# Decode selection spread over the first attention tasks, window keys scored beside the projections, S5 steps set one tile apart

## The chip, the core and the metric

The program runs on one core of a Trainium2 chip. The metric is the device time of one execution in microseconds, the median of repeated runs. The core has a matmul engine (PE, with its weight loads as PEld), a vector engine (DVE), a scalar engine (ACT), GpSimd (POOL) and a sync engine (SP) that does nothing but issue transfers and read registers. Each engine runs its own instructions in the order in which they are written, and waits on semaphores for the others.

## What is computed

One inference step of a single layer for two groups of tokens with shared weights: a prompt of 512 tokens and 8 decode sequences of one token, each with 2048 cached positions in 16 pages of 128. After an RMSNorm the input projection gives queries, keys and values of three branches, branch gates, 512 S5 channels and merge gates. Attention has three branches: over compressed blocks, over selected blocks of 64 (16 of 33, chosen by the compressed branch's probabilities), and over a window of 512:

```python
s = jnp.einsum('bqghd,bngd->bqghn', q, kc) * scale
p = masked_softmax(s, (c_end[None, :] <= qpos[:, None])[None, :, None, None, :])
imp = p.sum(axis=3)
...
imp_sel = cs[..., hi] - cs[..., lo]
...
_, idx = lax.top_k(score, k_sel)
...
s = jnp.einsum('bqghd,bqgksd->bqghks', q, k_g) * scale      # selected blocks
...
s = jnp.einsum('bqghd,bwgd->bqghw', q, kw) * scale           # window
...
return g[..., 0:1] * o_cmp + g[..., 1:2] * o_slc + g[..., 2:3] * o_win
```

Beside it runs S5, a diagonal complex state space with 64 states per 16 channels; a gated merge, an output projection and an MLP of width 4096 follow.

## The kernel before

Every engine's instructions are written out by hand in one block per engine. Five stretches follow each other.

**Projections.** `UNITS` is a hand-written list of PE units. A `gemm` unit is one tile of 128 output channels for all 520 tokens (16 matmuls, line 1863). Its two PSUM banks alternate between two pairs, and a unit may start when ACT has emptied the pair used two units earlier (`open_pair`, semaphore `pair_free`). The S5 work stands among them: `chunk_ends(ii)` (line 1970) gives DVE the inputs of one of four scans, `y` units (lines 1937 to 1939) use its result, and `st` transposes the final states. `ENDS_BEHIND` says after which unit each `chunk_ends` comes. During the key and value tiles, `key_scores(k)` (line 1987) multiplies the decode queries with the raw cached keys of the selected branch, 8 pages per unit, in 32 matmuls of 32x32 weights and 256 columns; `KEYS_BEHIND` places its 16 units. DVE transposes each unit's keys first (line 1445), SP and POOL each load half of its pages into seven buffers, of which the last three are used in turn.

**Compression.** `layer1`, `layer2` and their evacuations compress the cached and the new keys and values (lines 2032 to 2043), with the prompt's compressed scores between.

**Decode selection.** After the last compression unit come, on an otherwise empty PE: the decode scores against compressed keys (line 2062), transposes of the window's cached keys from the slabs `winrows (0, bh)` with their score products (`key_t`, `key_s`, lines 1840 and 2114), the block sums (2128), DVE's ranking of 33 block scores by 32x33x33 comparisons (1605 to 1610), the expansion of the chosen blocks to a mask (2135 to 2137), DVE's masking and maxima of 2048 scores (`selected`, lines 1578 and 1581), ACT's exponentials (1127, 1130), normalisation (1627, 1635), and PE transposes of all probabilities (`head_probs`, line 2082).

**Attention tasks.** 48 tasks of the prompt (`TASKS`; tasks 0 to 7 have one key tile per query tile, 8 to 15 two, 16 to 31 three, 32 to 47 four). In step n PE does `scores(n)` (2144), `probs(n-2)` (1840, transposes) and `values(n-3)` (2176, 2181); DVE masks and takes the maximum (1650, 1652), the reciprocal (1657), scales half of the probabilities (636) and copies half of the transposes (1670); ACT does the exponential (1152), the other copies (1161) and the output copy (1166); POOL scales the other half. `V_AT` places twelve decode steps at n = 1, 5, 9, ... 45: for each half of the batch one `own` step (2195, 2198), one `win` step and four `page` steps (2206), which multiply decode probabilities with cached values.

**The rest.** S5's GLU (`U_GLU`), the merge, the output projection and the MLP (line 2268).

SP works through `PLAN`, a list of slabs of 2 MB that rotate through `NS` = 3 slots: the slab n waits until slab n-3 has been used (`slab_used`). A `winrows` slab is 4 transfers, a `vpage` slab is 16 transfers of 128 KB, each behind a register load of its page number (lines 751 to 756).

Of the kernel before, what the change touches and what calls it, by code (L numbers as in the profile page):

```python
# [6 lines left out]
ALU = mybir.AluOpType  # L7
# [6 lines left out]
P = 128  # L14
# [49 lines left out]
CO_HSUMT = CO_HSUM + 32  # L64
CO_BM = CO_HSUMT + P
# [7 lines left out]
CO_HSUMT2 = CO_PERM + P  # L73
CO_PERMT = CO_HSUMT2 + P
CO_BM2 = CO_PERMT + P
CO_ALL = CO_BM2 + NB


def shape_constants():
# [9 lines left out]
    c[:, CO_HSUM:CO_HSUM + 32] = i[:, None] // HPG == np.arange(32)[None, :]  # L89
    c[:32, CO_HSUMT:CO_HSUMT + P] = i[None, :] // HPG == np.arange(32)[:, None]  # L90
    c[:, CO_BM:CO_BM + NB] = i[:, None] // NH == np.arange(NB)[None, :]
# [8 lines left out]
    c[:32, CO_HSUMT2:CO_HSUMT2 + P] = (NG * (i // HPG % NB) + i // 32)[None, :] == np.arange(32)[:, None]  # L100
    c[:, CO_BM2:CO_BM2 + NB] = i[:, None] // HPG % NB == np.arange(NB)[None, :]
    j = np.arange(NSEL)
    tie = np.broadcast_to((j[None, :] < j[:, None]).astype(np.float32), (32, NSEL, NSEL)).copy()
    return c, tie
# [9 lines left out]
def stream_plan():  # L114
# [9 lines left out]
    plan += [("winrows", (0, bh), 4, 0) for bh in range(2)]  # L124
# [26 lines left out]
def projection_units():  # L151
# [8 lines left out]
            ("y", 2), q_units[2], q_units[3], ("y", 3), ("st",)]  # L160
    prev = None
    for c in range(3):
        for m in range(4):
            rest.append(("gemm", ("win", (C_KV + KVW * c, 512)), m, P, ("kv", c, m)))
            if prev is not None:
                rest.append(("tr", *prev))
            prev = (c, m)
# [10 lines left out]
def label(unit):  # L178
# [12 lines left out]
KEYS_BEHIND = {("kv", 0, 1): (0, 1), ("tr", 0, 1): (2,), ("tr", 0, 2): (3,), ("tr", 0, 3): (4, 5), ("tr", 1, 0): (6,),  # L191
               ("tr", 1, 1): (7,), ("tr", 1, 2): (8, 9), ("tr", 1, 3): (10,), ("tr", 2, 0): (11,),
               ("tr", 2, 1): (12, 13), ("tr", 2, 2): (14,), ("tr", 2, 3): (15,)}
# [3 lines left out]
def build(nc, a):  # L197
    with ExitStack() as ctx:
# [116 lines left out]
        sw_read = sem("sw_read")  # L315
# [4 lines left out]
        xt_full = sem("xt_full")  # L320
        xt_ready = sem("xt_ready")
        xt_used = sem("xt_used")
# [14 lines left out]
        s_full = sem("s_full")  # L337
# [94 lines left out]
        XT = QO[:, 6224:8272].rearrange("p (s c) -> p s c", s=4)  # L432
# [7 lines left out]
        kcT = R[:, 5216:5216 + 8 * 2 * (NC + 2)].rearrange("p (b q n) -> p b q n", b=8, q=2)  # L440
# [3 lines left out]
        SA = QO[:, 4160:6209]  # L444
        SAT = SA[:, 0:2048].rearrange("p (x a t) -> p a x t", a=4, t=32)
        SW = R[:, 13921:14434]
        SC = R[:, 14434:14563]
        IMP = R[0:32, 14564:14697]
        SSEL = R[0:32, 14700:14733]
        SELX = R[:, 14740:14773]  # L450
        GDN = R[:, 14774:14776]
        CMPB = R[0:32, 9824:10913].rearrange("p (j i) -> p j i", j=NSEL)
        CMPA = R[0:32, 10913:12002].rearrange("p (j i) -> p j i", j=NSEL)
        MORE = R[:, 12002:12002 + CO_ALL - CO_N]
        PERM, HSUMT2, PERMT = (MORE[:, c - CO_N:c - CO_N + P] for c in (CO_PERM, CO_HSUMT2, CO_PERMT))
        BM2 = MORE[:, CO_BM2 - CO_N:CO_ALL - CO_N]
        TIE = R[0:32, 12400:13489].rearrange("p (j i) -> p j i", j=NSEL)
        GH = R[:, 13500:13548]
# [12 lines left out]
        PCF = [R[:, c:c + 512].rearrange("p (h n) -> p h n", n=32) for c in (15968, 16796, 17308, 3072)]  # L471
# [95 lines left out]
        def key_count(k):  # L567
            return 64 if k < 4 else 64 * ((k - 4) // 3 + 1)

# [35 lines left out]
        KR = [(2 * jj + bh, p) for bh in range(2) for p in range(2) for jj in range(4)]  # L605

# [6 lines left out]
        R_SE, R_IMP = 1, 4  # L613
        CS_K = 5
        PT_BANK = (0, 1, 2, 3, 5, 6, 7, 5, 6, 7)
# [35 lines left out]
        def _(sp):  # L651
# [40 lines left out]
            def key_loads(*units):  # L692

                sp.wait_ge(pages_in, 16)
                for k in units:
                    wait_key_buffer(sp, k)
                    for x in range(0, 8, 2):
                        at = 8 * k + x
# [4 lines left out]
            for n, (kind, arg, count, _) in enumerate(PLAN):  # L703
# [7 lines left out]
                if kind == "win":  # L711
# [13 lines left out]
                    if arg[0] == C_GN:  # L725
                        key_loads(10, 11, 12, 13)
# [8 lines left out]
                elif kind == "cmp":  # L735
# [6 lines left out]
                    key_loads(14, 15)  # L742
                elif kind == "winrows":
                    kv, bh = arg
                    dst = S.rearrange("p (b g c) -> p b g c", b=4, g=4)
                    for b4 in range(4):
                        src = a["state_kv_win"][4 * bh + b4 if kv else 2 * b4 + bh].rearrange("(g t) k x d -> t k g (x d)", t=P)[:, kv]
                        sp.dma_start(dst[:, b4], src).then_inc(done, 16)
# [45 lines left out]
        def _(pool):  # L794
# [67 lines left out]
            for k in range(NKU):  # L862
                wait_key_buffer(pool, k)
                for x in range(1, 8, 2):
                    at = 8 * k + x
# [13 lines left out]
            pool.wait_ge(xt_used, len(KR))  # L879
# [39 lines left out]
        def _(act):  # L919
# [65 lines left out]
            for u, unit in enumerate(UNITS):  # L985
# [3 lines left out]
                if kind == "gemm" and unit[4][0] != "gn":  # L989
# [10 lines left out]
                    else:  # L1000
                        dst = zst[:, to[2] % 2, :]
# [5 lines left out]
                elif kind == "tr":  # L1007
# [15 lines left out]
                    nkv += 1  # L1023
                    continue
# [52 lines left out]

            act.wait_ge(k_done, NKU)
            act.wait_ge(s5_store, 32)
# [9 lines left out]

            def xt_evac(r, w):  # L1090
                act.wait_ge(xt_full, r + 1)
                if r >= 4:
                    act.wait_ge(xt_used, r - 3)
                bank = 6 + r % 2
                nc.scalar.activation(XT[:, r % 4, 0:w], PS[:, bank, 0:w], ACT.Copy).then_inc(xt_ready, 1)

# [1270 lines left out]
```

## Time and profile before

| what | us |
|---|---|
| median of 3 runs (lowest, highest) | 1380.7 (1379.45, 1381.42) |
| the profiled execution's own time | 1380.93 |
| its span in the trace | 1378.5 |
| projections with S5, to the first compression unit | 306 |
| compression, to its last product | 147 |
| decode selection, to the second task's scores | 46 |
| attention tasks | 185 |
| GLU, merge, MLP and end | 694 |

Between the span and the profiled execution's own time lie 2.4 us. In a row of the time line, "x" counts the records, of which a matmul with 32-bit data has two, and the square bracket is the engine's idle time just before the row and what ended it. PEclk is the granted clock as a share of the full one.

### The profile page before, as it was taken

The numbers are of one execution on the slowest core, as the hardware profiler recorded it, in microseconds if no ns is written. First come the engines' busy times: TensorE is split into PE (matmuls) and PEld (weight loads), VectorE is DVE, ScalarE is ACT, GpSimd is POOL, SyncE is SP. The second block draws the span as 40 slices with busy tenths as digits, with TensorE's granted clock in tenths as the row PEclk, the third lists the DMA queues.
The fourth block names the chain that finished last, engine by engine and source line by source line (L and its number), as shares of the span: only waits on it lengthen the run. The fifth ranks groups of instructions, "written<-read, shape, count | busy, mean of one in ns | idle before, by whom it ended". The sixth has DMA issues, their size and how long they took to land.

```text
span 1378.5 us, 20620 instructions
## 1 busy us (share of the span) xinstructions
PE 1255.7 (91%) x7760; PEld 1020.2 (74%) x7760; DVE 830.2 (60%) x1369; ACT 302.0 (22%) x831; POOL 356.2 (26%) x422
## 2 busy tenths in 40 slices
PE   6999899999999668889999999995999999999996
PEld 5878776668887445555678888784888888888885
DVE  6779332227888467776775545657565465467445
ACT  3363311120010345555410111114000000000012
POOL 5942324312220012222211111110111112413542
PEclk9999999999999879999999999996999999999998
DMA  9333445547667323433554222412113123132101
GB/s 227 72 110 115 147 110 167 159 154 258 237 242 259 93 76 113 129 102 118 157 238 125 70 83 85 176 62 76 62 62 122 61 73 111 62 109 75 62 0 62
DMA packets 124050, 166.15 MB, mean 121 GB/s; under 512 B 38512, under 2 KB 92448, under 8 KB 119600
## 3 DMA queue, kind: packets, MB, share of 16 engines
q1 hardware_dynamic: 105488, 104.73, 24.4%
q0 software_dynamic: 8080, 50.58, 10.3%
q10 hardware_dynamic: 10384, 9.53, 2.1%
q8 instruction: 62, 1.02, 0.3%
q14 instruction: 36, 0.29, 0.1%
HBM read 159.34 MB, written 13.84 MB: 126 GB/s over the span
## 4 chain that ended last, share of the span: by engine, by line
PE 79%; DVE 10%; ACT 6%; issue 4%; another core or an unknown queue 1%; DMA 0%; POOL 0%; DVEq 0%; ACTq 0%; PEldq 0%; POOLq 0%
PE PS L2268 43%; PE PS L1863 11%; PE PS L2032 9%; PE PS L1840 4%; PE PS L1987 2%; ACT R L1152 2%; DVE small L1652 2%; PE PS L2176 2%; PE PS L2144 2%; PE PS L2206 1%; DVE PS L1650 1%; ACT R L1161 1%; ACT KVU L1051 1%; DVE hT L1255 1%
## 5 line engine op out<-in xcount | busy, mean ns | idle before, releaser
L1863 PE MATMUL PS<-hT,stream 128*128 128x260 f32 (+1 forms) x800 | 188.6, 397 | 7.7 <-ACT KVU L1053 4.1
L1863 PEld LDWEIGHTS PS<-hT,stream 128*128 128x128 f32 (+1 forms) x800 | 154.4, 195 | 40.1 <-issue 4.5
L2268 PE MATMUL PS<-R,stream 128*128 128x260 f32 x720 | 168.9, 383 | 2.5 <-PE PS L2268 2.5
L2268 PEld LDWEIGHTS PS<-R,stream 128*128 128x128 f32 x720 | 135.7, 190 | 25.8 <-issue 5.5
L2268 PE MATMUL PS<-R 128*128 128x260 f32 x576 | 130.8, 383 | 3.3 <-DVE R L1815 2.1
L2032 PE MATMUL PS<-R 128*128 128x256 f32 (+1 forms) x544 | 121.6, 383 | 5.2 <-DVE R L1493 2.4
L2268 PEld LDWEIGHTS PS<-R 128*128 128x128 f32 x576 | 109.3, 190 | 21.1 <-DVE R L1815 2.5
L2268 PE MATMUL PS<-R,QO 128*128 128x260 f32 x544 | 123.6, 383 | 1.4 <-DVE QO L1696 1.4
L1770 DVE TENSOR_TENSOR R<-PS,R 128x260 f32<-128x260 f32 x100 | 42.6, 426 | 126.2 <-PE PS L2268 125.5
L2032 PEld LDWEIGHTS PS<-R 128*128 128x128 f32 x544 | 101.8, 196 | 22.2 <-issue 5.8
L2268 PEld LDWEIGHTS PS<-R,QO 128*128 128x128 f32 x544 | 103.3, 190 | 17.6 <-DVE QO L1696 1.8
L1770 DVE TENSOR_TENSOR KVU<-PS,KVU 128x260 f32<-128x260 f32 x92 | 39.1, 426 | 101.3 <-PE PS L2268 90.8
L2268 PE MATMUL PS<-hT,stream 128*128 128x260 f32 x384 | 94.8, 390 | 3.8 <-PE PS L2268 3.2
L1840 PEld LDWEIGHTS PS<-consts,R 128*128 128x128 f32 (+1 forms) x424 | 48.1, 146 | 56.6 <-ACT R L1161 41.9
L1493 DVE STREAM_TRANSPOSE R<-stream 128x2048 f32<-128x2048 f32 (+1 forms) x34 | 75.2, 2233 | 20.8 <-PE PS L1987 9.8
L636 POOL TENSOR_SCALAR R<-R,small 128x128 f32<-128x128 f32 (+3 forms) x64 | 48.3, 758 | 151.3 <-DVE small L1657 151.3
L2268 PEld LDWEIGHTS PS<-hT,stream 128*128 128x128 f32 x384 | 73.1, 193 | 18.9 <-issue 7.0
L1840 PE MATMUL PS<-consts,R 128*128 128x128 f32 (+1 forms) x424 | 62.8, 291 | 26.4 <-ACT R L1161 22.2
L1152 ACT ACTIVATE R<-PS,small 128x128 f32<-128x128 f32 (+3 forms) x128 | 66.0, 524 | 86.1 <-DVE small L1652 66.0
L866 POOL DMA_INDIRECT R<-in_cache_kv_slc,row_kv x56 | 53.4, 953 | 119.1 <-DVE R L1445 53.0
L1445 DVE STREAM_TRANSPOSE R<-R 128x2048 f32<-128x2048 f32 x14 | 31.9, 2299 | 86.4 <-PE PS L1987 86.4
L1205 ACT ACTIVATE R<-PS 128x260 f32<-128x260 f32 x56 | 21.4, 386 | 270.5 <-PE PS L2268 270.5
(419 smaller groups left out, 1942.2 us busy)
## 6 DMA issues: line engine op xcount, KB each, us to landing
stream<-in_cache_kv_slc SPq DMA_DIRECT2D x128, 128.0 KB
stream<-in_w_mlp_up SPq DMA_DIRECT2D x8, 2048.0 KB
stream<-in_w_mlp_down SPq DMA_DIRECT2D x8, 2048.0 KB
stream<-in_w_in SPq DMA_DIRECT2D x4, 2048.0 KB
stream<-in_state_kv_win SPq DMA_DIRECT2D x16, 512.0 KB
stream<-in_w_in SPq DMA_DIRECT2D x8, 1024.0 KB
out_kv_win_sample<-in_state_kv_win POOLq DMA_DIRECT2D x1, 8176.0 KB, 43.3
R<-in_cache_kv_slc SPq DMA_DIRECT2D x56, 128.0 KB
```

The costliest lines, as they stand in the source:

```text
L636: return eng.tensor_scalar(S, S, ainv[:, k:k + 1], gtm[:, t, col:col + 1], ALU.mult, ALU.mult)
L866: pool.indirect_dma_start(key_pages(k)[:, x, :], None, slc_rows, bass.IndirectOffsetOnAxis(ap=row_kv[:, at:at + 1], axis=0)).then_inc(keys ...
L1152: ins = nc.scalar.activation(PP[:, n % 2, j, c0:c0 + P * (t + 1)], score_block(n, j, c0), ACT.Exp, bias=amx[:, k:k + 1], accum_out=asm[:, ...
L1445: V.transpose(KT[k % 2], KL[key_buffer(k)]).then_inc(kt_ready, 1)
L1493: V.transpose(ROWST[:, w % 3, 0:256 * ns].rearrange("p (s x) -> p s x", x=256), slab(s)[:, 0:512 * ns].rearrange("p (s k x) -> p k s x", k ...
L1652: V.reduce_max(amx[:, k:k + 2 * nx], S[:, :, 0:P * (t + 1)], AX, negate=True).then_inc(as_max, 1)
L1770: V.tensor_tensor(to, product_of(w, i), other, ALU.add).then_inc(pr_added, 1)
L1840: return nc.tensor.transpose(out, in_, ident[0:rows, 0:rows])
L1863: ins = M(pair(u)[0:w, hf, 0:HALF], lhs[k], rhs[k][:, HALF * hf:HALF * hf + HALF], start=(k == 0), stop=(k == n - 1))
L1987: ins = M(PS[32 * g:32 * g + 32, 4 + a4, cols], QM[rows, 256 * b + c0:256 * b + c0 + 32], keys[rows, :, c0:c0 + 32], start=(k == 0 and dh ...
L2032: ins = M(out, w1c[:, kind, x, :], rhs, start=(x == 0), stop=(x == 7))
L2268: ins = M(product_of(w, i), lhs[:, k, :], rhs[:, k, :], start=(k == 0), stop=(k == nk - 1))
```

## The change

- `winrows (0, bh)` slabs leave the plan. The window's cached keys become four more units of `key_scores` ahead of the sixteen (`NWU` = 4), each with two sequences' keys: 64 matmuls of 32x32 weights and 128 columns. SP alone loads them, in two transfers per unit. The page units, now numbers 4 to 19, all go through the three buffers in turn. ACT copies the window scores out of PSUM after the fourth unit (`sw_ready`), for which the first page unit waits. `KEYS_BEHIND` is set anew.
- `chunk_ends(0)` goes from behind `h0` to behind `q 7`, and `st` from behind `y 3` to behind the first key/value tile, whose evacuation now waits for `hs_ready`.
- `key_t`, `key_s` and `xt_evac` go. The rest of the selection is cut into pieces: `selection(n)` on DVE stands at the end of the steps n = 0, 3, 5, 7, 8, 9, 10 and 11, `selection_products(n)` on PE in steps 2 and 6, two exponentials on ACT in steps 8 and 10, and `head_probs` of six of the ten groups in steps 14 to 19 (`PROBS_AT`). Everything of it in PSUM lies in bank 4.
- The ranking compares 9x33 pairs on 128 partitions in place of 33x33 on 32.
- The twelve decode steps move to n = 20, 21, 23, 25, 28, 31, 32, 33, 36, 39, 42 and 45.
- The branch gates' product moves into the compression stretch; constants and buffers are laid out anew.

```diff
-ENDS_BEHIND = [("h0",), ("q", 4), ("y", 0), ("y", 1)]
+ENDS_BEHIND = [("q", 7), ("q", 4), ("y", 0), ("y", 1)]
...
-NKU = 2 * NB
+NWU = NB // 2
+NKU = NWU + 2 * NB
...
+                    if k < NWU:
+                        for b2 in range(2):
+                            src = a["state_kv_win"][2 * k + b2].rearrange("(g t) k x d -> t k g (x d)", t=P)[:, 0]
+                            sp.dma_start(key_pages(k)[:, 4 * b2:4 * b2 + 4, :], src).then_inc(keys_sp[k], 16)
+                        continue
...
+        N_PC, N_IMP, N_SEL, N_SELX, N_MASK, N_SWE, N_SAE, N_SWP, N_SAP = 0, 2, 5, 6, 7, 8, 10, 10, 11
+        PROBS_AT = {14: 8, 15: 4, 16: 5, 17: 6, 18: 7, 19: 9}
...
-        V_AT = {1 + 4 * i: step for i, step in enumerate(V_STEPS)}
+        V_AT = dict(zip((20, 21, 23, 25, 28, 31, 32, 33, 36, 39, 42, 45), V_STEPS))
...
+                if n == N_MASK + 1:
+                    selected(0)
+                    selected(1)
+                if n == N_MASK + 2:
+                    selected(2)
+                    selected(3)
+                    V.reduce_max(dmx[:, 1:2], pmx, AX, negate=True).then_inc(samax, 1)
+                if n == N_SWP:
+                    dve.wait_ge(sexp, 1)
...
+                if n == N_SAP:
+                    dve.wait_ge(saexp, 1)
...
-            for r in range(len(KR) + 1):
-                if r < len(KR):
-                    key_t(r)
-                if r % 4 == 1 and r >= 5 or r == len(KR):
-                    key_s((r - 1) // 4 * 4 - (4 if r < len(KR) else 0))
-                if r == R_IMP:
-
+            def selection_products(n):
+
+                if n == N_IMP:
                     pe.wait_ge(pc_ready, 1)
...
+                selection_products(n)
+                if n in PROBS_AT:
+                    head_probs(PROBS_AT[n])
+                if n == min(V_AT):
+                    pe.wait_ge(pt_ready, 10)
                 if n in V_AT:
                     decode_values(*V_AT[n])
```

PE behind the last compression unit, before. Line 1840 is a transpose, 2062 the decode scores, 2114 the window's scores; the exponentials, `head_probs` and tasks come only after these:

```order
L2062 MATMUL PS<-R 32x129 x16
L2064 MATMUL PS<-small,consts 128x48
L1840 MATMUL PS<-consts,stream 128x128 x20
L2128 MATMUL PS<-R,consts 32x127
L1840 MATMUL PS<-consts,stream 128x128 x4
L2114 MATMUL PS<-QO,R 32x512 x4
L1840 MATMUL PS<-consts,stream 128x128 x16
L2114 MATMUL PS<-QO,R 32x512 x4
```

The same place now. Line 2099 is the decode scores, 2148 the tasks' scores, 2134 the block sums:

```order
L2099 MATMUL PS<-QO,R 32x129 x16
L1866 MATMUL PS<-consts,QO 128x128 x16
L2148 MATMUL PS<-KVU,QO 128x128 x12
L1866 MATMUL PS<-consts,R 128x128 x4
L2134 MATMUL PS<-R,consts 128x127
L2148 MATMUL PS<-KVU,QO 128x128 x4
L1866 MATMUL PS<-consts,R 128x128 x4
L2180 MATMUL PS<-R,KVU 64x256 x2
```

The 64 transposes of window keys and their 16 products are gone from here, and the tasks' scores follow 16 transposes behind the decode scores.

DVE at the steps 7 to 9 of the tasks, before (1650 mask, 1652 maximum, 1657 reciprocal, 636 scaling, 1670 copy):

```order
L1652 TENSOR_REDUCE small<-PS 128x4
L1657 RECIPROCAL small<-small 128x4
L636 TENSOR_SCALAR R<-R,small 128x128 x2
L1670 COPY R<-PS 128x2x128
L1650 TENSOR_TENSOR PS<-PS,consts 128x4x128
```

The same now, in step 8 (1675 mask, 1677 maximum, 1682 reciprocal, 632 scaling, 1695 copy, 1589 and 1592 `selected`):

```order
L1677 TENSOR_REDUCE small<-PS 128x4
L1682 RECIPROCAL small<-small 128x4
L632 TENSOR_SCALAR R<-R,small 128x128 x2
L1695 COPY R<-PS 128x2x128
L1589 TENSOR_TENSOR R<-R 128x512
L1592 TENSOR_REDUCE small<-R 128x1
L1589 TENSOR_TENSOR R<-R 128x512
L1592 TENSOR_REDUCE small<-R 128x1
L1675 TENSOR_TENSOR PS<-PS,consts 128x4x128
```

Four instructions of the selection stand between the copy of one task and the mask of the next.

PE among tasks 26 to 34 now (2210 a `win` or `page` step, 2199 and 2202 an `own` step, 2180 and 2185 values); before, one step stood in every fourth task:

```order
L2210 MATMUL PS<-stream,R 16x256 x16
L2148 MATMUL PS<-KVU,QO 128x512 x2
L1866 MATMUL PS<-consts,R 128x128 x6
L2180 MATMUL PS<-R,KVU 64x128 x6
L2199 MATMUL PS<-kvs,R 16x256 x8
L2202 MATMUL PS<-R 16x256 x4
L2148 MATMUL PS<-KVU,QO 128x512 x2
L1866 MATMUL PS<-consts,R 128x128 x6
L2180 MATMUL PS<-R,KVU 64x128 x6
L2185 MATMUL PS<-R 64x128 x2
L2210 MATMUL PS<-stream,R 16x256 x16
```

The twelve steps, all behind task 19, stand at two to three tasks' distance.

## Rows read from the trace of the kernel before

**Rows 1.** The page, busy shares and the chain that ended last.

```profile
PE 1255.7 (91%) x7760; PEld 1020.2 (74%) x7760; DVE 830.2 (60%) x1369; ACT 302.0 (22%) x831; POOL 356.2 (26%) x422
...
PE 79%; DVE 10%; ACT 6%; issue 4%; another core or an unknown queue 1%; DMA 0%; POOL 0%; DVEq 0%; ACTq 0%; PEldq 0%; POOLq 0%
```

**Rows 2.** Windows: length, busy us (instructions) by engine, PEclk, DMA share, GB/s.

```profile
452.00:504.00 52.00, 34.28 (x261) 24.65 (x260) 28.29 (x64) 22.16 (x53) 4.12 (x9) 0.76 0.30 88
...
517.00:552.00 35.00, 28.15 (x256) 17.87 (x257) 25.08 (x49) 18.76 (x76) 9.15 (x16) 0.95 0.38 114
```

**Rows 3.** Time line, PE in the selection and first tasks.

```profile
455.10 1.95 PE L2062 MATMUL PS<-R 128*32 128x129 f32 x32 [1.54 <-DVE R L1561]
...
491.08 6.12 PE L2082 MATMUL PS<-R,QO 128*128 128x128 f32 x32 [10.17 <-DVE R L1629]
...
498.89 0.72 PE L2144 MATMUL PS<-KVU,QO 64*128 64x128 f32 x8 [0.62 <-ACT R L1139]
...
503.27 1.23 PE L2144 MATMUL PS<-KVU,QO 64*128 64x128 f32 x8
```

**Rows 4.** Time line, DVE and ACT at the selection's start.

```profile
456.25 0.67 DVE L1520 TENSOR_TENSOR R<-R,small 128x496 f32<-128x496 f32 x1
...
458.31 0.27 DVE L1589 TENSOR_REDUCE small<-R 128x1 f32<-128x127 f32 x1
...
459.57 0.60 ACT L1095 ACTIVATE QO<-PS 128x512 f32<-128x512 f32 x1 [0.17 <-PE PS L1840]
460.18 1.28 ACT L1122 ACT_TABLE_LOAD   x1
461.48 0.40 ACT L1122 ACTIVATE R<-R,small 128x127 f32<-128x127 f32 x1
```

**Rows 5.** Time line, PE in the attention tasks and at their end.

```profile
573.09 0.92 PE L2144 MATMUL PS<-KVU,QO 64*128 64x384 f32 x4
...
580.86 0.92 PE L2144 MATMUL PS<-KVU,QO 64*128 64x384 f32 x4
...
586.78 0.92 PE L2144 MATMUL PS<-KVU,QO 64*128 64x384 f32 x4
...
668.94 1.92 PE L2206 MATMUL PS<-stream,R 128*16 128x256 f32 x32
...
684.05 14.29 PE L1863 MATMUL PS<-KVU,stream 128*128 128x260 f32 x64
```

**Rows 6.** Time line, DVE's selection work and one wait in the tasks.

```profile
464.60 1.28 DVE L1605 TENSOR_TENSOR R<-R 32x1089 f32<-32x1089 f32 x1
...
480.78 0.69 DVE L1578 TENSOR_TENSOR QO<-QO,R 128x512 f32<-128x512 f32 x1
...
489.27 1.29 DVE L1627 TENSOR_SCALAR QO<-QO,small 128x2049 f32<-128x2049 f32 x1
...
523.10 0.70 DVE L1650 TENSOR_TENSOR PS<-PS,consts 128x512 f32<-128x512 f32 x1 [1.11 <-PE PS L2144]
```

**Rows 7.** SP: time line of slab issues, then its waits (total, times, longest).

```profile
517.12 35.65 SPq L755 DMA_DIRECT2D stream<-in_cache_kv_slc  x32
552.81 2.08 SPq L748 DMA_DIRECT2D stream<-in_state_kv_win  x4
...
SPq L754 <- PE PS L2206: 30.2, 3, 13.4
```

**Rows 8.** Time line, PE in the projections.

```profile
160.38 15.98 PE L1863 MATMUL PS<-hT,stream 128*128 128x260 f32 x64 [4.13 <-ACT KVU L1053]
...
187.23 1.50 PE L1987 MATMUL PS<-R 32*32 32x256 f32 x64
...
221.80 2.08 PE L1987 MATMUL PS<-R 32*32 32x256 f32 x34 [1.52 <-issue]
...
301.83 1.76 PE L1955 MATMUL PS<-R 128*64 128x1 f32 x54 [0.30 <-PE PS L1863]
```

More of the change, by code:

```diff
@@ L166, in projection_units @@
                 rest.append(("tr", *prev))
+            if prev is None:
+                rest.append(("st",))
             prev = (c, m)
@@ L725, in _ @@
                     if arg[0] == C_GN:
-                        key_loads(10, 11, 12, 13)
+                        key_loads(*range(10, 17))
                 elif kind == "q":
@@ L1023, in _ @@
                     nkv += 1
+                    if (c, m) == (0, 2):
+                        act.wait_ge(k_done, NWU)
+                        for a4 in range(4):
+                            ins = nc.scalar.activation(SWT[:, a4], PS[:, 4 + a4, 0:P].rearrange("p (x t) -> p x t", t=32),
+                                                       ACT.Copy)
+                        ins.then_inc(sw_ready, 1)
                     continue
@@ L1141, in _ @@
                 ins.then_inc(pt_ready, 1)
+            act.wait_ge(l2_full, NB + 1)
+            act.dma_start(TIE.rearrange("p j i -> p (j i)"), a["consts"][:, CO_TIE:CO_ALL]).then_inc(tie_in, 16)
+            act.wait_ge(sc_max, 1)
+            nc.scalar.activation(SC[:, 0:NC], SC[:, 0:NC], ACT.Exp, bias=dmx[:, 0:1],
+                                 accum_out=dsm[:, 0:1]).then_inc(sc_exp, 1)
+            for v in range(4):
+                probs_evac(v)
             for n in range(NTK + 3):
@@ L1982, in key_scores @@
                 for dh in range(2):
[L1983 to L1989 removed]
+                    for b2 in range(2 if k < NWU else 1):
+                        for a4 in range(4):
+                            rows = slice(32 * a4, 32 * a4 + 32)
+                            for g in range(NG):
+                                c0 = 64 * g + 32 * dh
+                                if k < NWU:
+                                    b = 2 * k + b2
+                                    ins = M(PS[32 * g:32 * g + 32, 4 + a4, 0:P], QM[rows, 256 * b + c0:256 * b + c0 + 32],
+                                            keys[rows, 4 * b2:4 * b2 + 4, c0:c0 + 32],
+                                            start=(b == 0 and dh == 0), stop=(b == NB - 1 and dh == 1))
+                                else:
+                                    b, half = (k - NWU) // 2, (k - NWU) % 2
+                                    ins = M(PS[32 * g:32 * g + 32, 4 + a4, 256 * half:256 * half + 256],
+                                            QM[rows, 256 * b + c0:256 * b + c0 + 32], keys[rows, :, c0:c0 + 32],
+                                            start=(k == NWU and dh == 0), stop=(k == NKU - 1 and dh == 1))
                 ins.then_inc(k_done, 1)
@@ L2107, in key_s @@
-            def key_s(r0):
-                pe.wait_ge(xt_ready, r0 + 4)
-                if r0 == 0:
-                    pe.wait_ge(sc_max, 1)
-                for r in range(r0, r0 + 4):
-                    b, p = KR[r]
-                    jj, bh = b // 2, b % 2
-                    M(PS[32 * jj:32 * jj + 32, 4, :], QP[:, p, b, :], XT[:, r % 4, :],
-                      start=(bh == 0 and p == 0), stop=(bh == 1 and p == 1)).then_inc(xt_used, 1)
-                if r0 == 12:
-                    pe.wait_ge(xt_used, 16)
-                    pe.sem_inc(s_full, 1)
@@ L2208, in decode_values @@
                 ins.then_inc(slab_used, 1)
+            pe.wait_ge(pcp_ready, TT)
+            for v in range(4):
+                head_probs(v)
+            scores(0)
             pe.wait_ge(pt_ready, 4)
-            scores(0)
-            pe.wait_ge(pa_ready, 1)
-            for v in range(4, 8):
-                head_probs(v)
-            pe.wait_ge(p_ready, 1)
-            head_probs(8)
-            head_probs(9)
-            pe.wait_ge(pt_ready, 10)
             for n in range(NTK + 3):
```

327 lines of the change are left out of this document (151 added, 176 removed).

## Prediction, made before the changed kernel had run

> **What bounds the kernel now.** I read the page first: PE is busy 91% of the span and makes up 79% of the chain of work that ended last, with 10% for DVE, 6% for ACT and 4% issue [rows 1]. So an edit pays where PE stands still, and costs where it gives PE work. Then the windows: from 452 to 504, the decode selection, PE is busy 34.28 of 52 us at a granted clock of 0.76, against 0.95 in the tasks [rows 2]. That is the one stretch in which PE is not the bound: DVE and ACT work off a serial chain there, and PE waits 10.17 us for its last part [rows 3]. Third, the time line of SP, since the change moves steps that wait for slabs: SP has slack now, it waits three times, 30.2 us in all, for a page step to give back a slot [rows 7].
>
> The profiled execution's own time, 1380.93, is 0.2 over the median of the three runs, 1380.7; the sum is made against 1380.93 and 0.2 is taken off at the end.
>
> **The change, part by part.**
>
> *Projections.* Moving `chunk_ends(0)` behind `q 7` changes the order of work and not its amount. `q 7` has to wait for ACT to empty its bank either way, and the first scan on DVE starts and ends about a unit's fraction later, ahead of its user. I cost it at nothing; the cover is that the `y` units come much later. Moving `st` takes it from in front of the key/value tile: today that tile begins after 4.13 us in which PE waits for ACT to evacuate `y 3`, and its 64 records then take 15.98, where 64 at full clock take 14.29 [rows 8, 5]. With `st` behind the first tile the wait is covered by that tile: -4.1 and -1.7, together -5.8.
> Against it stand the window units: four of 64 matmuls, 256 more. A page unit's 32 matmuls (64 records) last from 187.23 to the next unit's start at 188.65, 1.42 us, 44.4 ns each [rows 8]. The new ones have half the columns, 128 for 256. If the price goes by the instruction, 256 x 44.4 = 11.4; if by columns, 5.7. The nearest row at the small end is the one-column product: 54 records in 1.76 us, 33 ns a record, more than the 22 of a page unit [rows 8]. Few columns bought nothing there, though its weights are larger, so I take 11.4. Long runs of short matmuls also show pauses for which nothing but "issue" stands: one of 1.52 within such a unit [rows 8]. I add one, +1.5; bounds 0 and 4 x 1.52. Four more transposes on DVE and the further loads on SP lie beside PE's tiles. Sum: -5.8 + 11.4 + 1.5 = **+7.1**, bounds 0 and +12.
>
> *The gap.* Today the tasks' `scores(1)` start at 498.89 [rows 3]. Now, after the decode scores end at 455.10 + 1.95 = 457.05 [rows 3], DVE copies and takes a maximum over 128x127, under 0.3 each [rows 4]: 457.8 with the hand-over. ACT's table load 1.28 and the exponential 0.40 with its hand-over 0.2 [rows 4]: 459.7. The first of four evacuations of task 0's query transposes, 0.60 [rows 4]: 460.3; the other three end at 462.1 and `scores(1)` can start there. The 64 transposes and 16 products of window keys are gone, and ranking, masking, exponentials and normalising no longer stand ahead. 462.1 for 498.89 is **-36.8**. What is late next is DVE and ACT within the tasks.
>
> *Tasks from `scores(1)` to step 21.* Today this takes 580.86 - 498.89 = 82.0 [rows 3, 5]. Four of the decode steps before step 21 go behind it. A pair of tasks with a page step takes 580.86 - 573.09 = 7.77, without one 586.78 - 580.86 = 5.92 [rows 5]: -1.85 each, **-7.4**. What comes in is DVE's share of the selection, by step: n=0 0.75; n=3 1.5; n=5 the ranking, now 9x33 = 297 elements an instruction, five at about 0.46 (1089 take 1.28 [rows 6], so 0.35 and some fixed part) and four small ones, 2.8; n=7 1.5; n=8 four of 512 elements at 0.69 [rows 6] and their gaps, 2.9; n=9 the same and one small, 3.1; n=10 1.25; n=11 two like the 2049-element one at 1.29 [rows 6], 2.4. Sum 16.2. DVE is busy 25.08 of 35 us in tasks of this kind [rows 2] and waits for PE at some masks, 1.11 in one [rows 6]. The pieces stand between a task's copy and the next mask, the very place of that wait; for six of the eight I count 0.65 of it as cover, 3.9: +12.3. Bounds 0 (all in DVE's idle time, 28% of it) and 16.2. `head_probs` of six groups: 16 transposes, four groups, take 6.12 while the clock is low [rows 3], so 1.53 a group and 0.77 at the full clock: 4.6, of which 0.5 lies in waits, +4.1. The clock: in the first tasks after the selection the same eight records of scores take 1.23 for 0.72 [rows 3]; three tasks' worth, +1.5. So 82.0 - 7.4 + 12.3 + 4.1 + 1.5 = 92.5.
>
> *From step 21 to the end of the tasks.* Here the supply counts. Ten of the twelve decode steps use a slab, all ten now stand from n=21 on, and SP has three slots: when step 21 gives back the first, two pages' slabs lie ready for the eight page steps that follow. Behind it SP must issue six page slabs and one of window values. The page slabs' 32 transfers took 35.65, 1.11 each with the load of the page number, 17.8 a slab; the window slab's four 2.08 [rows 7]. While SP does so the DMA engines are busy 0.38 of the time [rows 2], so the time goes to issuing and not to moving data. It is 0.8 (the slot's release) + 6 x 17.83 + 2.1 + 2 for the last landing, an estimate, = 111.9 until the last page step. PE alone would need what it needs today, 668.94 - 580.86 = 88.1, and four steps more at 1.85: 95.5 [rows 5]. The later one decides: PE stands still 16.4 us for slabs. From the last step to the end, 684.05 - 668.94 = 15.1 [rows 5], stays. What is queued behind a waiting page step is the next task's scores, and behind these DVE and ACT. SP's own slabs for the GLU come later by the same amount, but land within those 15.1.
> Sum from `scores(1)`: 92.5 + 111.9 + 15.1 = 219.5, against 684.05 - 498.89 = 185.2 today: **+34.3**.
>
> Total: +7.1 - 36.8 + 34.3 = +4.6, 1385.5 for this execution and 1385.3 for the median.
>
> **Rivals.**
> *Supply does not bind.* If a page slab takes under (95.5 - 0.8 - 2.1 - 2) / 6 = 15.1 us, 0.94 a transfer, PE never waits and 16.4 come off: 1368.9. For it: the 35.65 are one sample, beside other traffic. Against: only 0.38 of DMA is in use there. The Trainium skill, "DMA: Bandwidth & Descriptors", section "Issuing engines are not separate DMA queues", speaks for this rival: it says that the time to initiate a DMA is usually small relative to the DMA itself. The trace disagrees here so far, with 1.11 us for 128 KB at a DMA share of 0.38.
> *Window units go by columns.* 5.7 in place of 11.4: 1379.6, no change. For it: PE is pipelined and 128 columns are half the work. Against: the 33 ns of a one-column record. The Trainium skill, "TensorE: Matmul & The Clock Gate", section "Wait — 56ns, not 53.3ns?", gives a start-to-start floor of about 25 ns however small the matmul is; by it alone the units would come near the cheap price, and no run here shows that floor.
> *The pieces vanish in DVE's idle time.* -12.3: 1373.0. For it: DVE is 28% idle in such tasks. Against: that idle time comes in parts of about one us, the pieces in parts of up to three, and each delays the next mask, on which ACT, then PE depend. It decides if a step with a piece is no longer than its neighbours.
> *PE falls to the low clock in the first fourteen tasks, and the result is clearly slower.* At the low clock a task's scores cost 1.23 - 0.72 = 0.51 more [rows 3], its transposes, of the same number, about as much again. Over fourteen tasks 14, less the 1.5 counted: 1397.8. For it: the 0.76 of the selection [rows 2], and DVE's pieces leave PE idle just there. Against: later small tasks run at 0.95 with PE busy 28.15 of 35 us [rows 2]. It decides if the granted clock of that stretch stays near the 0.76 of the selection, that is, mostly at the lower of its two levels (1.2 GHz).
>
> **How the numbers follow.** The sum's own case, 1383.5 to 1393 with the bounds of the pauses and pieces, has 0.45. Supply unbound 0.15; units by columns 0.15; pieces hidden 0.10; low clock 0.15. The range reaches from the first of the faster cases to just short of the slowest: 1370 to 1396. This measurement can tell about 0.2% from no change, 2.8 us: faster is supply and pieces, 0.25; same is the columns case, 0.15; slower the rest, 0.60.
>
> **What would show it.** In the profile after: `scores(1)` near 469 (462 and the 7 of the projections); the key/value tile with no wait of 4 us before it; window units of 2.8 us each (1.4 if by columns); step 21 at about 562; steps 5, 8, 9 and 11 longer by two to three us, with PE waiting for DVE; between steps 21 and 45 page steps that wait for a DMA, 16 us in all, and SP's issues without a break at 1.11 a transfer. It is wrong if SP still waits for slots there, if PE's granted clock falls below 0.8 in the first tasks, or if the projections do not get longer.

## The result and the profile after

The changed kernel took 1404.6 us (1402.2 to 1410.5, 8 runs) against 1381.1 before: ratio 1.0174, 95% interval 1.0158 to 1.0191. The direction was forecast, the size was not: 1385.3 was predicted, and the time lies 8.6 us above the range.

The page after, busy shares and the chain of work that ended last, answers to [rows 1]:

```profile
PE 1274.8 (91%) x8181; PEld 1028.4 (73%) x8181; DVE 835.0 (60%) x1381; ACT 293.6 (21%) x819; POOL 355.0 (25%) x422
...
PE 77%; DVE 8%; SPq 6%; issue 5%; ACT 2%; DMA 1%; POOL 0%; DVEq 0%; ACTq 0%; PEldq 0%; POOLq 0%
```

The shares hardly moved, and yet two entries of the chain tell the story: SPq, which had no share before, now has 6% (the slabs), and issue grew by a point. Where the time went is read off marks in PE's time line, the start of the same work in both kernels:

| stretch of PE | before | after | difference | predicted |
|---|---|---|---|---|
| start to first key unit | 176.3 | 168.6 | -7.7 | -5.8 |
| key units to first compression unit | 130.0 | 163.6 | +33.7 | +12.9 |
| compression to decode scores | 148.9 | 145.8 | -3.1 | 0 |
| decode scores to `scores(1)` | 43.8 | 5.9 | -37.9 | -36.8 |
| `scores(1)` to `scores(22)`, behind step 21 | 82.0 | 90.4 | +8.4 | +10.5 |
| `scores(22)` to the last page step | 88.1 | 113.5 | +25.4 | +23.8 |
| last page step to GLU | 15.1 | 16.6 | +1.5 | 0 |
| GLU to the end | 694.5 | 695.7 | +1.3 | 0 |

(`scores(1)` is the second half of the row at 483.06 below; its first record starts at 483.87.) The sum of the differences is +21.6, the difference of the spans 1400.0 - 1378.5 = 21.5. One row holds nearly all of the error: the stretch of the key units, 20.8 us more than predicted. (Why compression became 3.1 shorter was not looked into.)

PE's time line there, after (start, length, operation, records, idle before and what ended it), answers to [rows 8]:

```profile
161.34 7.28 PE L1889 MATMUL PS<-hT,stream 128*128 128x260 f32 x32 [1.34 <-issue]
168.56 0.40 PE L2017 MATMUL PS<-R 32*32 32x128 f32 x3
169.95 0.26 PE L2017 MATMUL PS<-R 32*32 32x128 f32 x1 [1.00 <-issue]
...
174.07 2.37 PE L2017 MATMUL PS<-R 32*32 32x128 f32 x128
176.36 7.28 PE L1889 MATMUL PS<-hT,stream 128*128 128x260 f32 x32
...
212.90 2.76 PE L2022 MATMUL PS<-R 32*32 32x256 f32 x128
215.59 7.28 PE L1889 MATMUL PS<-hT,stream 128*128 128x260 f32 x32
...
223.35 0.69 PE L2022 MATMUL PS<-R 32*32 32x256 f32 x26
...
227.80 2.23 PE L2022 MATMUL PS<-R 32*32 32x256 f32 x35 [1.72 <-issue]
229.96 8.94 PE L1889 MATMUL PS<-hT,stream 128*128 128x260 f32 x32
```

An undisturbed pair of page units takes 2.7 us (212.90 to 215.59), this one 6.6 (223.35 to 229.96), and the tile behind it 8.94 for 7.28: the granted clock is 0.75 from 223 to 230 and 0.81 from 230 to 239, behind 1.00 from 213 to 223. Such pairs come five times. An undisturbed window unit takes 176.36 - 174.07 = 2.29 us, 35.8 ns a matmul: between the 44.4 that I took and the 22.2 of a price by columns.

POOL's time line around the same microseconds, after:

```profile
201.75 0.95 POOL L867 DMA_INDIRECT R<-in_cache_kv_slc,row_kv  x1 [0.31 <-issue]
217.11 0.94 POOL L867 DMA_INDIRECT R<-in_cache_kv_slc,row_kv  x1 [14.41 <-DVE R L1446]
...
222.12 0.95 POOL L867 DMA_INDIRECT R<-in_cache_kv_slc,row_kv  x1 [0.30 <-issue]
...
225.87 0.95 POOL L867 DMA_INDIRECT R<-in_cache_kv_slc,row_kv  x1 [0.30 <-issue]
232.74 0.94 POOL L867 DMA_INDIRECT R<-in_cache_kv_slc,row_kv  x1 [5.92 <-DVE R L1446]
```

POOL issues gathers of page keys, one in 1.25 us, from 217.11 to 226.8, and the pauses lie there or just behind; when the undisturbed pair ran at 212.90, POOL stood idle. So it is throughout: the five disturbed pairs (223.35, 250.81, 267.26, 282.11, 298.10) are those that run while POOL issues a row of eight gathers, 10 us long, and the pairs that meet none of them (212.90, 239.37) have no pause. In the kernel before there are two such rows of eight, from 211.12 and from 246.49, and two disturbed units, at 217.12 and 252.72. The list of transfers from 176 to 332, after:

```profile
R<-in_cache_kv_slc,row_kv POOLq DMA_INDIRECT x52
```

The same list of the kernel before, from 176 to 306, has 36 of them. A reason stands in the diff: four of the seven buffers now hold window keys, so POOL can fetch only three page units ahead and the rest falls beside PE. Where PE works off two units in a row, their buffers come free together, and POOL issues eight gathers in a row.

What PE waited for, after (total, times, longest):

```profile
PE PS L2210 <- DMA stream<-in_cache_kv_slc: 15.1, 4, 4.1
PE PS L2022 <- issue: 10.3, 20, 1.7
...
PE PS L2017 <- issue: 4.5, 5, 2.0
```

PE from the decode scores to the GLU, after, answers to [rows 3, 5]:

```profile
477.94 1.95 PE L2099 MATMUL PS<-QO,R 128*32 128x129 f32 x32 [1.54 <-DVE R L1570]
...
483.06 1.52 PE L2148 MATMUL PS<-KVU,QO 64*128 64x128 f32 x16
486.91 0.71 PE L2148 MATMUL PS<-KVU,QO 64*128 64x128 f32 x8 [2.32 <-ACT R L1140]
...
574.23 0.92 PE L2148 MATMUL PS<-KVU,QO 64*128 64x384 f32 x4
...
612.27 3.56 PE L2210 MATMUL PS<-stream,R 128*16 128x256 f32 x32 [3.62 <-DMA stream<-in_cache_kv_slc]
...
687.71 3.39 PE L2210 MATMUL PS<-stream,R 128*16 128x256 f32 x32 [4.12 <-DMA stream<-in_cache_kv_slc]
...
704.28 14.29 PE L1889 MATMUL PS<-KVU,stream 128*128 128x260 f32 x64
```

The row at 483.06 is `scores(0)` and `scores(1)`, the one at 486.91 `scores(2)`; those at 574.23 and 704.28 are `scores(22)` and the GLU. And SP behind the second window slab, after, answers to [rows 7]:

```profile
613.40 72.38 SPq L756 DMA_DIRECT2D stream<-in_cache_kv_slc  x64
```

72.38 / 64 = 1.13 us a transfer without a break, as forecast; the page steps wait for it four times, and each runs at a lower clock afterwards, 3.0 to 3.6 us for 1.92 (from 650 to 656, around one of them, the granted clock is 0.50).

### The profile page after: what moved, and what is told of

Read it like the earlier page. It is cut to its first block, busy times and chain, and to the rows that moved or that the text cites. A ratio compares the mean times of both kernels' runs of the same rounds, so it can differ in the third digit from the quotient of the medians.

```text
span 1400.0 us, 21460 instructions
## 1 busy us (share of the span) xinstructions
PE 1274.8 (91%) x8181; PEld 1028.4 (73%) x8181; DVE 835.0 (60%) x1381; ACT 293.6 (21%) x819; POOL 355.0 (25%) x422
## 4 chain that ended last, share of the span: by engine, by line
PE 77%; DVE 8%; SPq 6%; issue 5%; ACT 2%; DMA 1%; POOL 0%; DVEq 0%; ACTq 0%; PEldq 0%; POOLq 0%
PE PS L2273 43%; PE PS L1889 14%; PE PS L2069 8%; SPq L755 3%; SPq L756 3%; PE PS L1866 3%; PE PS L2022 3%; DMA stream<-in_w_in 1%; DVE small L1677 1%; PE PS L2017 1%; PE PS L2180 1%; PE PS L1951 1%; PE PS L2148 1%; DVE R L1494 1%; DVE PS L1675 1%
## 5 line engine op out<-in xcount | busy, mean ns | idle before, releaser
L2273 PEld LDWEIGHTS PS<-R,stream 128*128 128x128 f32 x720 | 135.7, 190 | 25.9 <-issue 5.6
L2273 PEld LDWEIGHTS PS<-R 128*128 128x128 f32 x576 | 110.5, 192 | 21.5 <-DVE R L1841 2.5
L1446 DVE STREAM_TRANSPOSE R<-R 128x2048 f32<-128x2048 f32 x18 | 40.9, 2297 | 115.1 <-PE PS L2022 87.5
L867 POOL DMA_INDIRECT R<-in_cache_kv_slc,row_kv x64 | 60.8, 950 | 164.8 <-PE PS L1965 78.9
L1866 PE MATMUL PS<-consts,R 128*128 128x128 f32 (+1 forms) x403 | 61.4, 296 | 22.9 <-ACT R L1149 19.7
L1203 ACT ACTIVATE R<-PS 128x260 f32<-128x260 f32 x56 | 21.5, 386 | 272.2 <-PE PS L2273 272.2
```

What stands on the lines that cost most here:

```text
L867: pool.indirect_dma_start(key_pages(k)[:, x, :], None, slc_rows, bass.IndirectOffsetOnAxis(ap=row_kv[:, at:at + 1], axis=0)).then_inc(keys ...
L1866: return nc.tensor.transpose(out, in_, ident[0:rows, 0:rows])
L2273: ins = M(product_of(w, i), lhs[:, k, :], rhs[:, k, :], start=(k == 0), stop=(k == nk - 1))
```

## The experiments

**What holds PE up beside the key units.** Three theories: many short instructions in a row outrun PE's instruction supply; the bytes moved beside them hold it up; or one kind of transfer does. Some of these runs leave out work, or load other data than the kernel needs; they are there for their time alone. The first thins the window units.

```diff
+                                if k < NWU and (dh or b2):
+                                    continue
```

> The changed kernel, with 192 of the 256 matmuls of the four window units left out (each unit issues 16 in place of 64). Theory A, PE's instructions come in too slowly where many short matmuls follow each other: besides the 192 x 36 ns = 6.9 us of work, a good part of the 5.8 us of pauses named issue around the window units and the low clock behind them goes: about 1390. Theory B, the pauses come from the transfers that run beside the keys (page keys, window keys): only the 6.9 us go, 1397.7. Either way the time of the window units shows what 64 matmuls cost: 2.3 us by the profile of the changed kernel.

It took 1389.4 (ratio 1.0061, interval 1.0044 to 1.0078), 15.2 less than the changed kernel: 6.9 of work, and by subtraction 8.3 of pauses and clock. That is what theory A said, but in the page units the pauses stayed (10.5 us, for 10.3). Fewer instructions help where they are, which doesn't say what makes them late.

The second spreads each unit through the next tile.

```diff
                         ins = M(pair(u)[0:w, hf, 0:HALF], lhs[k], rhs[k][:, HALF * hf:HALF * hf + HALF],
                                 start=(k == 0), stop=(k == n - 1))
+                        drain(burst[0])
```

> The changed kernel, with the matmuls of each key unit spread through the next gemm tile, 4 or 8 behind each of its 16 matmuls, in place of all in one run; same work, same order of units. Theory A1, short runs of many instructions outrun the supply: the pauses (17.7 us from 128 to 340, 6.0 before the change) and the low clock behind them (some 8 us) go: about 1385. Theory A2, the supply limits the mean rate over this stretch: pauses of the same sum, 1402 to 1406. Theory B, transfers: also unchanged.

It took 1454.5 (1.056, 1.0509 to 1.0611), 50 us more. The pauses did go: none is left in the page units, 1.8 us in the window units. Another cost took their place. The time line of PE in this run, in a window unit and in a page unit:

```profile
176.78 0.71 PE L1898 MATMUL PS<-hT,stream 128*128 128x260 f32 x2
177.42 0.45 PE L2027 MATMUL PS<-R 32*32 32x128 f32 x16
177.80 0.71 PE L1898 MATMUL PS<-hT,stream 128*128 128x260 f32 x2
...
290.45 0.63 PE L2032 MATMUL PS<-R 32*32 32x256 f32 x8
291.01 0.70 PE L1898 MATMUL PS<-hT,stream 128*128 128x260 f32 x2
291.65 0.63 PE L2032 MATMUL PS<-R 32*32 32x256 f32 x8
```

One gemm matmul with eight short ones takes 1.02 us; apart they take 7.1 / 16 + 8 x 0.036 = 0.73. With four page matmuls it is 1.20 for 0.44 + 4 x 0.044 = 0.62. So going from a 128x128 tile to 32x32 ones and back costs 0.29 to 0.58 us, sixteen times a tile. Gathers are not in it: POOL issues none here from 170 to 200, and the rounds of 1.02 run all through that stretch. The theory's 1385 is missed by far. The run shows page matmuls between tiles passing without a pause while POOL issues (from 291.4 to 296.1, for one). But POOL issues no more than four gathers in a row in this run, so it is left open whether the spreading or the shorter rows took the pauses away.

The third takes the transfers away.

```diff
                 for k in units:
                     wait_key_buffer(sp, k)
+                    if k >= 7:
+                        continue
...
                 wait_key_buffer(pool, k)
+                if k >= 7:
+                    continue
```

> The changed kernel, with the page keys of units 7 to 19 not loaded (SP and POOL skip 104 transfers of 128 KB; the units multiply the keys of units 4 to 6 again), PE's instructions unchanged. Theory A, instruction supply: pauses between 160 and 332 as before, 1402 to 1406. Theory B, the page transfers slow PE or its instructions down: the pauses of the page units (10.3 us) shrink below half and the low clock behind them goes, 1388 or less.

It took 1368.8 (0.9922, 0.9905 to 0.9939): 35.8 less, with the same instructions on PE. The theory of PE's instructions alone falls. Next, each half alone.

> The changed kernel, without POOL's half of the page keys of units 7 to 19 (52 gathers of 128 KB left out; those pages' keys of units 4 to 6 are used again); SP's half stays. The run without both halves took 1368.8, 35.8 less than the changed kernel. Theory P, the gathers are what holds PE's instructions up: most of it, 1370 to 1378. Theory S, SP's transfers with their register loads do: 1398 or more. Theory T, it goes by the bytes: half of it, about 1387.

> The changed kernel, without SP's half of the page keys of units 7 to 19 (52 transfers of 128 KB left out); POOL's gathers stay. Theory P: 1398 or more. Theory S: 1370 to 1378. Theory T, by the bytes: about 1387.

Without POOL's gathers 1368.9 (0.9924, 0.9902 to 0.9946), all of the gain; without SP's transfers 1396.9 (1.0126, 1.0105 to 1.0147), a gain of 7.8. Theory P misses both of its numbers by 1.1, S and T miss by 18 or more in one of the two; P holds. The two gains do not add up: SP's transfers cost something only beside the gathers. Without the gathers SP issues all through the bursts, and no page unit has a pause (a line of SP in the run without gathers):

```profile
216.94 39.19 SPq L701 DMA_DIRECT2D R<-in_cache_kv_slc  x28
```

It was then tried with every byte kept: ACT loads what POOL gathered.

```diff
-                for x in range(1, 8, 2):
-                    at = 8 * (k - NWU) + x
-                    pool.indirect_dma_start(key_pages(k)[:, x, :], None, slc_rows, bass.IndirectOffsetOnAxis(
-                        ap=row_kv[:, at:at + 1], axis=0)).then_inc(keys_pool[key_buffer(k)], 16)
...
+                    for x in range(1, 8, 2):
+                        at = 8 * (k - NWU) + x
+                        v = act.value_load(pages[0:1, at:at + 1], min_val=0, max_val=N_PHYS - 1)
+                        act.dma_start(key_pages(k)[:, x, :], slc[bass.DynSlice(v, 1)].rearrange("o t c -> (o t) c")
+                                      [:, 0:256]).then_inc(keys_pool[key_buffer(k)], 16)
```

> The changed kernel, with POOL's half of all page keys (64 gathers of 128 KB by row numbers) loaded by ACT instead, as transfers with a page number in a register, in the same buffers, at most three units ahead; bytes, buffers and PE's instructions unchanged. Without 52 of these gathers the kernel took 1368.9 (a run above), without SP's 52 transfers 1396.9. Theory P, POOL's gathers hold PE's instructions up, whatever the bytes: the pauses of the page units (10.3 us) go and the time falls to 1368 to 1378. Rival T, the bytes beside PE do: 1396 or more. Rival, ACT's 64 loads of about 1.1 us come late for the keys or delay its evacuations: over 1380 with PE waiting for ACT.

It took 1369.7 (0.9924, 0.9908 to 0.9941), 34.9 less than the changed kernel. The windows over the page units (length; PE, PEld, DVE, ACT, POOL busy; PEclk; DMA share; GB/s), first the changed kernel:

```profile
213.00:320.00 107.00, 94.78 (x1270) 67.86 (x1281) 31.65 (x14) 10.79 (x27) 43.54 (x46) 0.89 0.51 154
```

and the run with ACT's loads:

```profile
205.00:288.00 83.00, 78.52 (x1167) 59.85 (x1163) 31.49 (x15) 10.64 (x24) 2.05 (x2) 0.98 0.76 218
```

The DMA engines are busier (0.76 for 0.51) and move more, and yet PE has no pause for instructions in a page unit and its clock is 0.98. So it isn't bytes or bandwidth, but the gathers that POOL issues. What PE waits for in this run, from 150 to 345:

```profile
PE PS L2034 <- DVE R L1458: 3.7, 2, 3.2
PE PS L2029 <- issue: 2.5, 2, 1.7
```

So ACT's loads are not quite free: keys come late twice, 3.7 us. And 2.5 us of pauses stay in the window units, with no gather of page keys in the kernel, one of them behind 167 records in a row; so a part of the pauses does belong to the long runs of short matmuls. The Trainium skill, "DMA: Bandwidth & Descriptors", section "Issuing engines are not separate DMA queues", says that all transfers end up on the same 16 engines whoever starts them; from that one would expect no difference between POOL's and ACT's halves, and the runs differ by 34.9 us. The two halves differ in form too, a gather by row numbers for a transfer by a page number in a register, and no run separates the engine from the form. ACT's issues also end about where a burst begins, so that it is SP's line above, and not this run, that shows transfers issued during bursts without harm. By which path a gather delays PE's instructions (its descriptors, or the queue in which they stand) no run here tells.

**Whether the kernel before paid as well.** The two moved steps alone, on the kernel before:

```diff
-ENDS_BEHIND = [("h0",), ("q", 4), ("y", 0), ("y", 1)]
+ENDS_BEHIND = [("q", 7), ("q", 4), ("y", 0), ("y", 1)]
...
+            if prev is None:
+                rest.append(("st",))
...
+                        act.wait_ge(hs_ready, 1)
```

> The kernel before with one part of the change alone: chunk_ends(0) behind q 7 and st behind the first key/value tile. By the prediction's working the wait of 4.13 us in front of that tile and the low clock behind it go, -5.8; the two traces put the first key unit 7.7 us earlier, since a wait of 2.65 behind the second y unit goes as well. Theory: 1373 to 1375. Rival: the key units then start before their keys are there, or their pauses grow as they come closer to the loads, and it stays within 2 us of 1380.7.

It took 1379.5 (0.9995, 0.9985 to 1.0006): no difference. The rival's number is right, and the time line of PE says how (of the fastest of its ten runs, 1375.3, so only the kind of the wait is read from it):

```profile
163.31 8.73 PE L1866 MATMUL PS<-hT,stream 128*128 128x260 f32 x32 [4.12 <-issue]
```

The wait of 4.13 for ACT [rows 8] is gone, and a pause of 4.12 for instructions stands in its place, with POOL in its first row of gathers. Then the same with ACT's loads, and ACT's loads alone:

> The kernel before, with the two moved steps (a run above: 1379.5) and all of POOL's page keys loaded by ACT. Theory P: the kernel before pays for the gathers too; its pauses of 5.3 us in the page units and the low clock behind them go: 1362 to 1370. Rival: only the changed kernel, with its denser key units, is held up, and this one stays at 1376 or more.

> The kernel before with ACT's loads in place of POOL's gathers and without the two moved steps; with them it took 1358.6 (a run above). Beside the gathers the two moves were worth 1.1 us (1380.6 to 1379.5), where the prediction had 5.8. Theory: that gain was hidden by the gathers (a pause of 4.12 us took the place of the wait that the moves removed), so without the gathers the moves are worth the 5.8 to 7.7 again: 1364 to 1367. Rival: the moves are worth next to nothing in any case: 1358 to 1361.

They took 1358.6 (0.9838, 0.9821 to 0.9854), 3.4 below what was expected, and 1364.9 (0.9882, 0.9866 to 0.9899), as expected. The gathers cost the kernel before 16 us and the changed one 35; without them the moves are worth 6.3.

**Whether slabs are what the page steps wait for.** One page number read per slab:

```diff
-                        v = sp.value_load(pages[0:1, at:at + 1], min_val=0, max_val=N_PHYS - 1)
+                        if x == 0:
+                            v = sp.value_load(pages[0:1, at:at + 1], min_val=0, max_val=N_PHYS - 1)
```

> The changed kernel, with one page number read per page slab in place of 16 (all 16 transfers of a slab load the same page). Theory, SP's issue is what the page steps wait for (1.13 us per transfer with its register load, 0.52 in a slab without): the four waits of 15.1 us in all go, and with them the low clock behind each (the page steps of 3.0 to 3.6 us return to 1.9, the scores behind them too, together some 7 us): about 1383. Rival, the transfers themselves are late (bandwidth or landing): waits stay above 10 us, over 1398.

It took 1378.7 (0.9987, 0.9967 to 1.0007), 25.9 less. SP's time line behind the second window slab and PE's GLU in this run:

```profile
600.67 39.67 SPq L757 DMA_DIRECT2D stream<-in_cache_kv_slc  x64
...
681.36 14.29 PE L1890 MATMUL PS<-KVU,stream 128*128 128x260 f32 x64
```

0.62 us a transfer for 1.13, no page step waits, and the GLU starts 22.9 earlier. 1.0 of that was there at the decode scores already; 15.1 are waits, and the 6.8 left, by subtraction, go with the clock: granted 1.00 from 575 to 665 here, 0.94 from 574 to 688 in the changed kernel. The theory's 1383 was 4 too high. The load of the page number costs 0.51 us each, 8 us a slab.

The next one reads all page numbers and gives the first slot back earlier.

```diff
-        PROBS_AT = {14: 8, 15: 4, 16: 5, 17: 6, 18: 7, 19: 9}
+        PROBS_AT = {11: (8,), 12: (4,), 13: (5,), 14: (6,), 15: (7,), 16: (9,)}
...
-        V_AT = dict(zip((20, 21, 23, 25, 28, 31, 32, 33, 36, 39, 42, 45), V_STEPS))
+        V_AT = dict(zip((17, 18, 20, 22, 24, 28, 29, 31, 33, 37, 41, 45), V_STEPS))
```

> The changed kernel, with head_probs of the six groups in steps 11 to 16 in place of 14 to 19 and the twelve decode steps at 17, 18, 20, 22, 24, 28, 29, 31, 33, 37, 41, 45, so that SP gets its first slot back three tasks earlier and every later slab has about 3.8 tasks. Theory, the supply of page slabs alone causes the waits between steps 21 and 45: they go below 3 us in all, and the low clock behind them too, 1404.6 - 15.1 - 7.8 = about 1382. Rival, PE only waits elsewhere (the probabilities are not ready at step 11, or the slabs are late all the same): 1395 or more.

It took 1391.1 (1.0075, 1.0054 to 1.0095), 13.5 less, between theory and rival; its profiled execution was the longest of its runs, and there only 6.9 lie between the decode scores and the GLU, so the size is rough. PE's waits:

```profile
PE PS L2210 <- DMA stream<-in_cache_kv_slc: 8.5, 3, 4.1
```

More than half of the waits stayed. Two tasks earlier still, with ACT's loads:

```diff
+        PROBS_AT = {11: (8,), 12: (4, 5), 13: (6, 7), 14: (9,)}
...
+        V_AT = dict(zip((15, 16, 18, 20, 24, 28, 29, 31, 33, 37, 41, 45), V_STEPS))
```

> The run act, with head_probs in steps 11, 12 (two), 13 (two) and 14 and the decode steps at 15, 16, 18, 20, 24, 28, 29, 31, 33, 37, 41, 45. The run early kept waits of 8.5 us for slabs (at 24, 41, 45), since its first slot came back only two tasks before this one's. Theory: these go too, 15.1 + 7.8 = 22.9 us less than the run act, about 1350. Rival, two groups of probabilities in one task through one bank cost what the slabs save: within 3 us of act - 13.5, about 1360.

It took 1359.0 (0.9835, 0.9818 to 0.9851), 10.7 less than with ACT's loads alone, and the waits for slabs are down to:

```profile
PE PS L2222 <- DMA stream<-in_cache_kv_slc: 3.5, 3, 2.2
```

The theory's 1350 is missed by 9, and the rival's number fits (13.5 less than with ACT's loads alone, within 3 us). The trace speaks for the rival's mechanism too: in `head_probs` PE now waits for ACT's copies, where the run with ACT's loads alone has no such wait.

```profile
PE PS L2133 <- ACT R L1129: 3.6, 2, 2.1
```

That is 3.6 us of the missing 9; where the rest went wasn't tried.

| | page keys by POOL | by ACT |
|---|---|---|
| kernel before | 1381 | 1364.9 |
| before, two steps moved | 1379.5 | **1358.6** |
| changed kernel | 1404.6 | 1369.7 |
| changed, decode steps earlier | 1391.1 (from 17) | **1359.0** (from 15) |

Two versions beat the kernel before by 22 us, and they are level: as it stands the woven selection is worth nothing here. Their marks show why. From the decode scores (448.0 and 431.6) to the GLU (664.3 and 660.5) the woven one needs 216.3 us for 228.9, 12.6 less; up to the decode scores it needs 16.4 more, and the stretch of the key units alone 17.4 more (134.8 for 117.4). The profiled executions are 5.2 apart where the medians are 0.4 apart, so these marks are good to some us only.

## Why the prediction was wrong

By its own steps:

- **Projections, +7.1, measured +22.8 (with compression).** This is the step that failed, in the sentence "Four more transposes on DVE and the further loads on SP lie beside PE's tiles", which put a cost at nothing, together with "Long runs of short matmuls also show pauses ... I add one". The loads were looked at for whether the keys come in time (they do: PE waited 0.5 us for DVE there), not for what they do to PE. The pause of 1.52 [rows 8] was read as a property of the run of matmuls, and bounded by four. The runs show that POOL's gathers beside it make most of it: 52 of them in place of 36 fall beside the key units, the pauses there are 14.8 us in place of 5.3, and the rest of the loss lies in the rows around the pauses (the tile of 8.94 for 7.28, units at the lower clock). By the runs with ACT's loads the gathers cost 35 us now and 16 before, so the change cost 19 us through them, of the 20.8 by which this stretch was mispriced. What the pauses are without gathers, 2.5 us, is near the 1.5 taken. And the trace of before had more to read than one pause: seven, 5.3 us in all, in two units.
- **The moved steps.** The wait of 4.13 went, as predicted, and its worth is 6.3 without the gathers (5.8 predicted). With them it was 1.1.
- **Window units.** 35.8 ns a matmul, 9.2 us in all for the 11.4 taken. The rival that they go by columns (22.2) is out. The Trainium skill gives about 25 ns as the floor from start to start ("TensorE: Matmul & The Clock Gate", section "Wait — 56ns, not 53.3ns?"). The trace doesn't show that floor: these units take 35.8 ns a matmul, and 17.9 for each of its two records, which is below it.
- **The gap, -36.8, measured -37.9.** Right: `scores(1)` starts 5.9 us behind the decode scores, for the 7.0 predicted.
- **Tasks to step 21, +10.5, measured +8.4.** Near, though one wait was not in the sum: 2.3 us in which `scores(2)` waits for ACT's exponential. DVE after, in step 5:

```profile
500.81 0.45 DVE L1620 TENSOR_TENSOR R<-R 128x297 f32<-128x297 f32 x1
...
503.17 0.69 DVE L1627 TENSOR_SCALAR R<-R 32x9 f32<-32x9 f32 x4
```

  The ranking is 3.1 us from 500.81 to 503.9, and the large pieces, steps 8 to 11, are of the size taken: 2.9 (513.16 to 516.04) in step 8. So what came cheaper than priced is the cover, the clock or `head_probs`; no run separates these. Pieces hidden entirely would have been -12.3, so that rival is out too.
- **Supply, a stall of 16.4, measured 15.1 in four waits.** Right, and the run with one page number per slab shows the cause. Missed: some 6.8 us at the lower clock behind the waits. That the +25.4 of the stretch is close to +23.8 is luck: by subtraction 3.5 are left for the four steps that came in, which were priced at 7.4.
- **The slower rival** (low clock in the first fourteen tasks) gave 1397.8. Its sign was a clock near 0.76; it was 0.84 from 480 to 520 and 0.88 from 480 to 574, between that and the 0.95 of the tasks before. The time came out beyond this rival's for another reason.

## What to carry to other kernels

Ask of every transfer that a change moves not only if its data comes in time, but what runs beside it: here, gathers issued by POOL beside runs of short matmuls cost 16 us before the change and 35 after, and the same bytes issued by ACT with a page number in a register cause no such pause in the page units, and 3.7 us of late keys. A row with "issue" as its releaser is a question, and the engines' time lines in the same microseconds are where to look for its answer: here every disturbed page unit lies beside a row of eight gathers; the kernel before had 5.3 us of such pauses, and 16 us to be had behind them. Steps that give buffers back should be packed behind a serial chain only if the queue that refills these buffers can keep up: price it per transfer, register load and all, before moving them.

## What the runs showed that was not expected

- POOL's gathers (1.25 us each, 128 KB) delay PE's short matmuls, and not by the DMA share: it is 0.51 with pauses, 0.76 without. SP's transfers during the same bursts do not (28 in a row, 39.19 us, without a pause in a page unit), but add 7.8 us where gathers are.
- Alternating between a 128x128 and 32x32 tiles on PE costs 0.29 us a round with 128 columns and 0.58 with 256. In bursts the fixed part is smaller: 32 page matmuls take 1.42 us and 64 take 2.69, which leaves 0.15 for a whole burst, an estimate from these two.
- A page number read into a register by SP costs 0.51 us, as much as the issue of the transfer behind it (0.62 with one number per slab).
- Behind the four waits of 3.4 to 4.1 us a page step of 1.92 us takes 3.0 to 3.6, and the scores behind it up to 2.08 for 1.13.
